# A two-layer streaming encoder step: the first loads in another order, and the order tables drawn anew

**Profile.** How to read it: one execution, slowest core, us unless ns; L and a number is a source line. 1 busy time by engine, 2 the same in 40 slices (tenths; PEclk the granted TensorE clock), 3 DMA queues, 4 the chain that set the end, 5 groups by cost and what they waited for, 6 DMA issues and landing times.

```text
span 729.0 us, 20842 instructions; the slowest of 8 cores (719.5 to 729.0 us)
## 1 busy us (share of the span) xinstructions
PE 653.7 (90%) x8308; PEld 485.0 (67%) x8393; DVE 532.9 (73%) x1260; ACT 475.1 (65%) x929; POOL 338.2 (46%) x398
## 2 busy tenths in 40 slices
PE   0377877999999999999899899999999999999976
PEld 0255656678788788778687567667676667675744
DVE  0278777999999999998887756856685686556434
ACT  2257685779979999867579656546746756464331
POOL 7166566686887685679643641314061035010010
PEclk9997998999999999999999999999999999999999
DMA  8997413344730451211879674235434422343312
GB/s 157 189 169 107 94 41 80 125 135 160 138 108 2 144 150 73 80 60 31 197 157 193 222 184 132 66 115 178 126 137 132 158 82 76 123 145 126 107 33 73
DMA packets 37847, 87.57 MB, mean 120 GB/s; under 512 B 7279, under 2 KB 12655, under 8 KB 36086
## 3 DMA queue, kind: packets, MB, share of 16 engines
...
q0 software_dynamic: 4912, 18.23, 16.0%
...
## 4 chain that ended last, share of the span: by engine, by line
PE 54%; DMA 12%; DVE 11%; POOL 8%; ACT 7%; issue 6%; SPq 1%; POOLq 0%; DVEq 0%; ACTq 0%
PE psb L643 17%; PE psb L638 10%; PE psb L668 6%; PE psb L1004 5%; DMA t_xb<-xp 3%; DVE t_EA L1389 3%; DMA t_EA<-xp 2%; PE psb L1069 2%; DMA t_EA<-hd 2%; POOL t_thp L1741 2%; DMA t_catA<-cd 2%; PE psb L868 1%; DMA hd<-t_hx 1%; DMA t_EA<-bnd 1%; ACT t_EA L1140 1%
## 5 line engine op out<-in xcount | busy, mean ns | idle before, releaser
L1389 DVE SCALAR_TENSOR_TENSOR t_EA<-psb,t_par,t_EA 128x256 f32<-128x256 f32 x288 | 118.4, 474 | 12.0 <-ACT t_EA L1140 11.3
L668 PE MATMUL psb<-t_EA,t_Wab 128*128 128x259 bf16 x768 | 100.8, 281 | 1.8 <-DVE t_EE L1526 1.0
L1741 POOL TENSOR_TENSOR t_thp<-t_thp,t_EA 128x512 f32<-128x512 f32 (+1 forms) x54 | 63.9, 1184 | 49.4 <-ACT t_thp L1147 48.7
L668 PEld LDWEIGHTS psb<-t_EA,t_Wab 128*128 128x128 bf16 x768 | 73.5, 100 | 17.1 <-DVE t_EE L1526 1.4
L643 PE MATMUL psb<-t_Wab,t_EA 128*128 128x512 bf16 (+3 forms) x392 | 81.2, 349 | 4.0 <-DVE t_qnb L1405 0.9
L1762 POOL TENSOR_SCALAR t_rst<-t_st 128x1 f32<-128x1 f32 (+1 forms) x17 | 3.8, 221 | 146.5 <-ACT t_EA L1308 79.9
L638 PE MATMUL psb<-t_EA,t_Wab 128*128 128x128 bf16 (+1 forms) x1088 | 65.5, 218 | 0.8 <-DVE t_EA L1459 0.6
L638 PE MATMUL psb<-t_xb,t_Wab 128*128 128x128 bf16 (+1 forms) x1088 | 64.0, 217 | 1.7 <-DVE t_DT L1651 1.7
L638 PEld LDWEIGHTS psb<-t_xb,t_Wab 128*128 128x128 bf16 x1088 | 60.4, 98 | 5.2 <-issue 2.7
L638 PEld LDWEIGHTS psb<-t_EA,t_Wab 128*128 128x128 bf16 x1088 | 61.8, 98 | 2.8 <-DVE t_EA L1459 0.8
L643 PE MATMUL psb<-t_Wab,t_xb 128*128 128x512 bf16 (+1 forms) x252 | 60.1, 379 | 3.7 <-DVE t_DT L1651 1.8
...
## 6 DMA issues: line engine op xcount, KB each, us to landing
...
```

Of the source, the lines that this page charges most:

```text
L668: i = on.at(e.matmul(bank[b][:, 0:259], lhsT=WC(c)[:, j, k, :], rhs=XT[u % 2][:, k, :], start=(k == 0), stop=(k == 7)))
L1389: on.at(e.scalar_tensor_tensor(out=yv[k % 4], in0=bank[bk][:, r:r + 256], scalar=w, in1=yv[k % 4], op0=ALU.mult, op1=ALU.add)).then_inc(dv ...
L1741: on.at(e.tensor_tensor(out=pair_of(thp[:], W), in0=pair_of(thp[:], W), in1=pair_of(yv2(k), W), op=ALU.mult)).then_inc(pool_silu)
```

**Starting point.**

| what | us |
|---|---|
| time, median of 3 runs | 732.66 (729.12 to 732.87) |
| span of the profiled execution (core 6, the slowest) | 729.0 |
| spans of the eight cores | 719.5 to 729.0 |
| PE busy | 653.7 (90%) |
| DVE busy | 532.9 (73%) |
| ACT busy | 475.1 (65%) |
| POOL busy | 338.2 (46%) |

**Reference program.**

```python
def ab_layer(h, ...):                        # layer 0, prompt and sample
    z = rms_norm(h, norm_g) @ w_in           # w_in: 1024 x 3336
    a_q, a_k, a_v, a_g, b_qkv, b_g, b_beta, b_alpha = split_cols(z, AB_WIDTHS)
    q = rms_norm(a_q.reshape(Bn, T, 8, 64), q_norm)
    k = rms_norm(a_k.reshape(Bn, T, 2, 64), k_norm)
    o_a = swa_prompt(...) or swa_sample(...) # windowed attention with sinks
    o_a = o_a * silu(a_g)
    c, new_hist = causal_conv(b_qkv, conv_hist, conv_w)   # 3 x 512 channels, 4 taps, silu
    bq, bk, bv = jnp.split(c, 3, axis=-1)
    o_b, s_new = gated_delta_rule(l2_norm(bq), l2_norm(bk), bv, beta, g, s0, chunk)
    o_b = rms_norm(o_b, o_norm) * silu(b_g)
    return h + concatenate([o_a, o_b]) @ w_out

def pool_layer(h, ...):                      # layer 1
    z = rms_norm(h, norm_g) @ w_in
    # trailing means over 2, 4, 8, 16 tokens, a product per group, scale
    return h + (mixed * silu(gate)) @ w_out
```

**Modification.** The tables of all five engines are new: the same tasks, in another order, and with other banks. Nothing else differs. Up to where the first work begins:

```diff
 ORDER_PE (its first words)
-NB.0:0 PQ.0:1 NB.1:2 NB.2:3 PC.0.0.0:4 PC.1.0.0:5 MX:6 PC.1.0.1:7 PC.1.0.2:0 PC.1.0.3:2 PK.0:4 PK.1:3 PQ.1:5 PQ.2:7 PC.0.1.0:0
-PC.1.1.0:2 PK.2:1 PC.1.1.1:0 AT.0:4 MY:5 PC.1.1.2:3 AS.0.0.0:6 DT.0.0:5 AS.0.0.1:4 AS.0.0.2:2 AS.0.0.3:0 AS.0.0.4:5 PC.1.1.3:6
+NB.0:7 NB.1:2 NB.2:5 PC.0.0.0:3 PC.1.0.0:1 PC.1.0.1:6 PC.1.0.2:0 PC.1.0.3:4 PC.0.1.0:5 PC.1.1.0:3 PC.1.1.1:1 PC.1.1.2:4 PC.1.1.3:6
+PC.0.2.0:0 PC.1.2.0:2 DT.0.0:5 PC.1.2.1:7 PC.1.2.2:3 PQ.0:1 PK.0:4 PQ.1:6 PC.1.2.3:0 MX:2 PK.1:7 MY:5 PQ.2:3 AT.0:5 G.0.0:1 PK.2:6
...
 ORDER_POOL
-LD.5 NA.0 LD.12 LD.13 LD.2 LD.1 LD.7 LD.0 LD.6 LD.3 LD.8 LD.4 NA.1 NA.2 HO.0.0 CB.0.0.0 CB.0.0.1 CB.1.0.0 PK.0 PK.1 HO.0.1 NA.3 CB.1.0.1
-CB.0.1.0 LD.9 LD.10 CB.0.1.1 MZ PK.2 CB.1.1.0 HA.2 HO.0.2 CB.1.1.1 CB.0.2.0 DY3.0 CB.0.2.1 NA.4 DK.0.0 L1.0 LD.11 CB.1.2.0 CB.1.2.1 NA.5
+LD.13 LD.7 LD.12 NA.0 LD.2 LD.0 LD.1 NA.1 LD.3 NA.2 HO.0.0 LD.4 LD.5 CB.0.0.0 LD.6 LD.9 CB.0.0.1 CB.1.0.0 HO.0.1 CB.1.0.1 CB.0.1.0
+CB.0.1.1 NA.3 HO.0.2 CB.1.1.0 LD.11 CB.1.1.1 CB.0.2.0 CB.0.2.1 LD.8 PK.0 PK.1 LD.10 MZ PK.2 NA.4 CB.1.2.0 DY3.0 DK.0.0 HA.2 NA.5 KD.0.0
...
 ORDER_SP
-LI.0 LI.3 LI.7 LI.2 LI.6 LI.4 LI.5 LI.1 NA.1 NA.2 HO.0.2 NA.3 NA.4 MX PK.0 LI.8 SW CB.2.1.3 NA.5 CB.2.0.3 AC.0 SK.0 NA.6 SK.1 SK.3 SK.2
+LI.3 LI.7 LI.0 LI.1 LI.2 LI.4 NA.1 LI.6 LI.5 NA.2 NA.3 LI.8 MX NA.4 SW PK.0 AC.0 NA.5 NA.6 SK.0 CB.2.0.3 SK.1 CB.2.1.3 CB.2.2.3 AC.2 SK.2
...
```

More of the change, by code:

```diff
@@ L54 @@
[L54 to L57, removed]
@@ new lines @@
+LR.0.2:1 PK.3:6 AV.1.0:3 PC.2.0.2:0 PC.2.0.3:4 LX.0.2:25 PQ.4:1 LR.0.4:5 AV.1.1:0 PC.2.1.0:4 LX.0.4:50 PC.2.1.1:2 LR.0.8:5 PK.4:6
+AS.2.0.0:0 LX.0.8:00 DT.1.0:5 DT.1.1:3 AS.2.0.1:0 DW.0.0:4 PC.2.1.2:2 AV.2.0:0 AC.0:7 PC.2.1.3:1 G.2.0:3 PC.2.2.0:6 G.1.1:5 SW:17 DY2.1:4
+PC.2.2.1:2 AS.2.1.0:4 DG.1.0:3 SK.0:4 NB.5:1 G.2.1:7 AT.3:0 DV.1:2 AS.2.1.1:4 DG.1.1:3 PC.2.2.2:5 DK.1.0:21 AS.3.0.0:3 DK.1.1:04 NB.6:2
+PC.2.2.3:6 AS.3.0.1:4 AS.3.1.0:7 PQ.5:1 SK.1:3 AS.3.1.1:6 AT.4:4 L1.1:5 AC.1:0 PK.5:3 AV.2.1:5 SK.2:4 LR.1.2:2 PQ.6:7 AS.4.0.0:2 AC.2:6
@@ new lines @@
+AV.3.0:0 LX.1.2:42 AS.4.0.1:5 LR.1.4:6 PC.3.0.0:0 LX.1.4:56 SK.3:2 LR.1.8:4 PC.3.0.1:2 LX.1.8:41 PC.3.0.2:6 PC.3.0.3:5 LR.1.16:4 AV.3.1:0
+PC.3.1.0:3 LX.1.16:21 PC.3.1.1:4 SO:2 G.3.0:1 LR.1.32:5 PC.3.1.2:2 LX.1.32:60 AV.4.0:5 PK.6:6 LC1.1:3 PC.3.1.3:4 LC2.1:5 G.4.0:3 DT.2.0:0
+DW.1.0:1 DW.1.1:5 PC.3.2.0:4 PC.3.2.1:7 AS.4.1.0:5 DT.2.1:0 SA.1.0:16 G.3.1:2 AT.5:7 AC.3:1 AS.4.1.1:4 SB.1.0:51 PC.3.2.2:3 AV.4.1:0
+G.4.1:4 NB.7:1 DY2.2:0 NB.8:5 DG.2.0:2 DG.2.1:7 PC.3.2.3:0 AS.5.0.0:6 AS.5.0.1:1 AS.5.1.0:5 DK.2.0:67 SA.1.1:12 PQ.7:5 AS.5.1.1:0 AT.6:3
@@ new lines @@
+AV.5.0:2 DK.2.1:17 PC.4.0.0:6 PC.4.0.1:4 L1.2:0 SB.1.1:71 AS.6.0.0:3 G.5.0:0 AS.6.0.1:7 LR.2.2:1 PK.7:3 LX.2.2:27 PC.4.0.2:6 LR.2.4:2
+AS.6.1.0:1 DV.2:7 AV.5.1:4 PC.4.0.3:2 AS.6.1.1:1 PC.4.1.0:7 LX.2.4:51 PC.4.1.1:3 PC.4.1.2:5 LR.2.8:1 AT.7:6 G.6.0:2 LX.2.8:41 PC.4.1.3:6
+AC.4:4 OC.0.0:0 PQ.8:7 AS.7.0.0:1 LR.2.16:3 PK.8:2 PC.4.2.0:1 PC.4.2.1:0 LX.2.16:45 G.5.1:3 LR.2.32:4 PC.4.2.2:2 LX.2.32:65 AV.6.0:4
+AC.5:7 DT.3.0:6 PC.4.2.3:3 LC1.2:0 G.6.1:4 NB.9:1 LC2.2:5 NB.10:0 AV.6.1:7 AS.7.0.1:3 DW.2.0:5 G.7.0:2 DW.2.1:3 PC.5.0.0:7 OC.1.0:0
@@ new lines @@
+PC.5.0.1:1 SA.2.0:56 PC.5.0.2:3 AS.7.1.0:5 PC.5.0.3:4 AS.7.1.1:7 DT.3.1:1 PQ.9:0 SB.2.0:72 AC.6:1 PK.9:6 PC.5.1.0:3 PC.5.1.1:4 PC.5.1.2:5
+AT.8:7 G.8.0:2 O.0.0:3 DY2.3:4 PC.5.1.3:1 DG.3.0:6 DG.3.1:4 G.7.1:0 DK.3.0:72 AS.8.0.0:4 PQ.10:3 AV.7.0:4 AS.8.0.1:2 DK.3.1:16 AV.7.1:5
+AS.8.1.0:7 AS.8.1.1:4 DV.3:2 AT.9:6 L1.3:7 PC.5.2.0:5 AC.7:1 LR.3.2:7 PC.5.2.1:4 SA.2.1:67 AV.8.0:1 LX.3.2:26 AS.9.0.0:7 AS.9.0.1:0
+SB.2.1:12 NB.11:6 LR.3.4:7 AS.9.1.0:1 G.8.1:0 LX.3.4:71 PC.5.2.2:2 LR.3.8:7 AV.8.1:4 AS.9.1.1:5 PC.5.2.3:1 NB.12:7 LX.3.8:46 PK.10:5
@@ new lines @@
+LR.3.16:4 G.9.0:7 LX.3.16:64 LR.3.32:6 AC.8:4 PC.6.0.0:2 PC.6.0.1:6 LX.3.32:13 PC.6.0.2:0 LC1.3:5 PC.6.0.3:1 DT.4.0:4 LC2.3:3 PQ.11:5
+DW.3.0:3 PC.6.1.0:6 AV.9.0:3 DW.3.1:1 PC.6.1.1:2 DT.4.1:0 G.10.0:4 AV.9.1:1 AT.10:3 G.9.1:7 PK.11:4 PC.6.1.2:1 PC.6.1.3:6 AS.10.0.0:3
+AS.10.0.1:2 G.10.1:0 NB.13:7 NB.14:3 PC.6.2.0:1 AS.10.1.0:4 AS.10.1.1:5 AT.11:7 DY2.4:2 PC.6.2.1:6 PK.12:4 AV.10.0:5 DG.4.0:2 PC.6.2.2:3
+PC.6.2.3:5 DG.4.1:7 PQ.12:2 G.11.0:1 AC.9:7 PC.7.0.0:6 PC.7.0.1:0 PQ.13:7 AS.11.0.0:5 AS.11.0.1:2 AS.11.1.0:1 AV.10.1:3 PK.13:5
@@ new lines @@
+AS.11.1.1:2 AT.12:6 DK.4.0:40 DK.4.1:12 PC.7.0.2:3 AV.11.0:4 AC.10:0 AS.12.0.0:6 AS.12.0.1:1 AS.12.1.0:2 PC.7.0.3:0 L1.4:1 AV.11.1:6
+O.0.1:4 LR.4.2:2 PQ.14:1 LX.4.2:42 AS.12.1.1:0 PC.7.1.0:3 LR.4.4:7 PC.7.1.1:6 LX.4.4:02 PK.14:7 AC.11:5 PC.7.1.2:4 LR.4.8:2 PC.7.1.3:3
+LX.4.8:56 PC.7.2.0:2 AV.12.0:0 DV.4:5 PC.7.2.1:6 G.12.0:3 G.11.1:4 PC.7.2.2:0 PC.7.2.3:5 NB.15:2 AT.13:4 G.12.1:6 NB.16:3 AS.13.0.0:4
+AS.13.0.1:5 AS.13.1.0:0 AV.12.1:2 AS.13.1.1:4 AV.13.0:5 PC.8.0.0:3 LR.4.16:0 PC.8.0.1:4 OC.1.1:1 PC.8.0.2:7 LX.4.16:25 PC.8.0.3:0 O.1.0:1
@@ new lines @@
+AT.14:5 PQ.15:2 PK.15:1 PQ.16:3 LR.4.32:4 SA.3.0:60 O.1.1:7 AC.12:4 AV.13.1:0 AS.14.0.0:1 OC.2.0:6 SB.3.0:42 O.2.0:5 PC.8.1.0:2 PC.8.1.1:0
+PK.16:5 G.13.0:7 G.14.0:4 PC.8.1.2:0 PC.8.1.3:1 AS.14.0.1:6 AS.14.1.0:2 PC.8.2.0:7 SA.3.1:63 PC.8.2.1:5 G.13.1:4 LX.4.32:60 PC.8.2.2:1
+AT.15:7 AS.14.1.1:6 G.14.1:2 SB.3.1:40 PC.8.2.3:7 LC1.4:5 O.2.1:3 AS.15.0.0:0 G.15.0:6 AV.14.0:4 AS.15.0.1:7 AC.13:2 AS.15.1.0:5 OC.2.1:1
+LC2.4:0 AT.16:7 AS.15.1.1:3 AV.14.1:2 G.16.0:4 AV.15.0:1 AV.15.1:2 DT.5.0:0 DW.4.0:5 DT.5.1:7 DW.4.1:3 AS.16.0.0:6 AS.16.0.1:2 O.3.0:1
@@ new lines @@
+O.3.1:0 AC.14:2 G.15.1:5 AV.16.0:2 SA.4.0:06 G.16.1:7 OC.3.0:6 DY2.5:3 AS.16.1.0:4 O.4.0:1 AS.16.1.1:6 DG.5.0:3 SB.4.0:14 DG.5.1:0
+DK.5.0:32 O.4.1:1 DK.5.1:04 O.5.0:6 E2.0:4 L1.5:2 O.5.1:3 EU.0.0:4 LR.5.2:5 SA.4.1:02 EU.0.1:1 E2.1:7 LX.5.2:03 OC.3.1:4 DV.5:1 LR.5.4:6
+SB.4.1:20 EG.0.0:7 EP.0.0:2 LX.5.4:05 EG.0.1:6 LR.5.8:2 EU.1.0:7 LX.5.8:35 O.6.0:2 LR.5.16:5 EP.0.1:1 EM.0.0:4 LX.5.16:30 EM.0.1:1
+LR.5.32:6 EU.1.1:3 LX.5.32:64 O.6.1:7 LC1.5:6 EO.0.0:1 LC2.5:4 E2.2:6 DT.6.0:0 DT.6.1:3 DW.5.0:1 EO.0.1:5 DW.5.1:2 EU.2.0:7 EG.1.0:0
@@ new lines @@
+OC.4.0:3 EP.1.0:5 EG.1.1:1 EP.1.1:3 O.7.0:0 EM.1.0:7 EG.2.0:1 DY2.6:0 SA.5.0:26 DG.6.0:4 EM.1.1:0 EG.2.1:3 DG.6.1:7 DK.6.0:54 EU.2.1:0
+SB.5.0:61 O.7.1:3 DK.6.1:25 E2.3:1 AV.16.1:6 EP.2.0:4 EO.1.0:3 L1.6:2 EO.1.1:7 LR.6.2:1 EP.2.1:0 EU.3.0:2 OC.4.1:3 LX.6.2:61 EM.2.0:4
+EU.3.1:0 AC.15:6 EM.2.1:1 EG.3.0:3 EP.3.0:6 SA.5.1:54 EO.2.0:2 LR.6.4:7 EO.2.1:3 LX.6.4:67 SB.5.1:42 E2.4:5 O.8.0:1 EM.3.0:3 LR.6.8:7
+EG.3.1:2 LX.6.8:71 EU.4.0:5 DV.6:1 O.8.1:6 EP.3.1:7 LR.6.16:0 EU.4.1:4 LX.6.16:07 EG.4.0:3 LR.6.32:0 E2.5:5 AC.16:1 EG.4.1:6 OC.5.0:5
@@ new lines @@
+EM.3.1:2 LX.6.32:47 EU.5.0:0 LC1.6:1 EO.3.0:7 LC2.6:4 EO.3.1:5 O.9.0:3 DT.7.0:4 OC.5.1:1 DW.6.0:2 DW.6.1:5 DT.7.1:0 EG.5.0:6 EP.4.0:2
+O.9.1:4 EG.5.1:0 EU.5.1:3 DY2.7:7 O.10.0:1 SA.6.0:40 O.10.1:7 EM.4.0:0 EP.4.1:5 SB.6.0:42 E2.6:1 EP.5.0:6 EM.4.1:7 DG.7.0:5 EP.5.1:3
+DG.7.1:0 EU.6.0:1 DK.7.0:27 DK.7.1:45 EO.4.0:6 EG.6.0:3 EO.4.1:7 SA.6.1:56 EG.6.1:1 L1.7:6 EM.5.0:3 EU.6.1:4 LR.7.2:2 EP.6.0:0 OC.6.0:7
+EM.5.1:3 LX.7.2:62 EP.6.1:4 SB.6.1:57 LR.7.4:0 EO.5.0:3 LX.7.4:62 O.11.0:1 LR.7.8:4 EO.5.1:7 LX.7.8:35 EM.6.0:4 E2.7:7 LR.7.16:2 O.11.1:3
@@ new lines @@
+EU.7.0:0 OC.6.1:5 EM.6.1:4 LX.7.16:21 EU.7.1:7 EG.7.0:3 LR.7.32:6 EP.7.0:4 EP.7.1:1 EG.7.1:7 LX.7.32:05 EO.6.0:6 DV.7:2 LC1.7:3 O.12.0:0
+LC2.7:1 EO.6.1:7 DT.8.0:0 DT.8.1:5 DW.7.0:4 E2.8:3 EM.7.0:1 DW.7.1:4 O.12.1:2 EU.8.0:3 EG.8.0:6 EP.8.0:4 EM.7.1:2 EU.8.1:1 SA.7.0:30
+EG.8.1:2 SB.7.0:65 DY2.8:0 EO.7.0:7 EO.7.1:3 E2.9:5 DG.8.0:7 EM.8.0:4 SA.7.1:62 EP.8.1:0 EU.9.0:1 DK.8.0:45 EM.8.1:3 EG.9.0:7 DG.8.1:5
+EU.9.1:4 DK.8.1:10 EO.8.0:6 EP.9.0:1 L1.8:0 SB.7.1:35 EO.8.1:4 E2.10:2 EG.9.1:5 LR.8.2:0 EU.10.0:3 OC.7.0:1 LX.8.2:64 EP.9.1:2 EU.10.1:5
@@ new lines @@
+LR.8.4:3 O.13.0:0 EM.9.0:4 LX.8.4:16 EM.9.1:7 EG.10.0:2 LR.8.8:6 O.13.1:4 EP.10.0:0 E2.11:1 LX.8.8:72 DV.8:6 EO.9.0:5 LR.8.16:4 EM.10.0:7
+EO.9.1:0 EU.11.0:6 LX.8.16:20 EP.10.1:5 EP.11.0:6 EG.10.1:3 LR.8.32:0 OC.7.1:1 EG.11.0:5 O.14.0:1 LX.8.32:32 EM.10.1:4 LC1.8:7 EU.11.1:0
+EO.10.0:4 LC2.8:2 EO.10.1:6 EM.11.0:0 E2.12:4 DW.8.0:3 O.14.1:5 SA.8.0:16 EG.11.1:4 EP.11.1:6 SB.8.0:71 EU.12.0:0 DW.8.1:2 EG.12.0:1
+SA.8.1:56 EU.12.1:7 SB.8.1:24 EM.11.1:3 EG.12.1:1 OC.8.0:3 EO.11.0:5 O.15.0:2 O.15.1:3 E2.13:0 EO.11.1:6 OC.8.1:0 EP.12.0:2 EP.12.1:4
@@ L107 @@
+EU.13.0:3 EM.12.0:5 O.16.0:7 EM.12.1:0 O.16.1:1 EO.12.0:5 EO.12.1:3 EP.13.0:5 EU.13.1:2 EG.13.0:4 EP.13.1:0 E2.14:2 EG.13.1:1 EM.13.0:3
+EU.14.0:7 EM.13.1:0 EG.14.0:4 EO.13.0:7 EO.13.1:5 E2.15:1 EU.14.1:2 EU.15.0:5 EG.14.1:4 EU.15.1:1 EP.14.0:6 EP.14.1:0 EG.15.0:3 EM.14.0:6
+EM.14.1:7 E2.16:2 EG.15.1:4 EU.16.0:5 EU.16.1:3 EP.15.0:5 EO.14.0:6 EP.15.1:2 EO.14.1:4 EP.16.0:3 EM.15.0:0 EM.15.1:7 EG.16.0:2 EG.16.1:1
+EP.16.1:3 EO.15.0:0 EM.16.0:2 EO.15.1:1 EM.16.1:6 EO.16.0:4 EO.16.1:5
 """
 ORDER_ACT = """
-NA.0 NB.0 PQ.0 NA.1 NA.2 NB.1 NB.2 PC.0.0.0 CA.0.0.0 CA.0.0.1 CA.0.0.2 CB.0.0.0 CA.0.0.3 CA.1.0.0 CA.1.0.1 CB.0.0.1 CA.1.0.2 CA.1.0.3
@@ new lines @@
+CB.1.2.0 PQ.2 MW AT.0 G.0.0 PK.2 AS.0.0.0 AS.0.0.1 AS.0.0.2 AS.0.0.3 AS.0.0.4 DY1.0 AS.0.1.0 NB.3 AS.0.1.1 DY3.0 G.0.1 AS.0.1.2 AS.0.1.3
```

(31 more changed lines are left out.)

210 lines of the change are left out of this document (64 added, 146 removed).

**Predicted.** The prediction took the start as bound by loads and the middle, 150 to 300 us, as at PE's limit. From 732.7 us it took 9 us kept gain and added 1 us for redrawn tables: about 725 us, range 715 to 736.

**After the run.** Change in run time: +3.0%.

The new kernel is slower: 754.2 us (median of 4 runs, 751.1 to 758.4) against 732.8 us, a ratio of 1.0296 with a 95% interval of 1.0261 to 1.0331.

A forecast was written before the change was run, and what follows sets the result against it.

The forecast's parts named there:

- The first step: Kernel start: x of tiles 0 to 2 and constants load first, so transposes and first convolution products start 12 to 14 us sooner.
- The gain kept from it: Of the earlier start, 4 to 5 us are left for later c1, c2, q, kv and gates; about 9 us kept.
- The step that failed: Rest of the kernel: redrawn tables may move it a few microseconds either way, counted as 1 us lost.
- The premise beside it: 150 to 300 us: PE busy 145.16 of 150 us, at its limit, so a start gain should arrive at the end.
- The way to the other side: Late q, kv and caches hold first units' attention and delta rule; more PE waits mid-kernel: about 737 us, slower chance 0.15.

**Why the prediction was wrong.**

**The main cause.** The redrawn order tables moved weight loads of the second layer into the busiest DMA stretch of the kernel, and put stores and reads of SyncE behind commands that wait. Half of layer 1's output weights (1 MB) is issued at 438 us instead of 254 us, the first megabyte of layer 1's input weights that could be issued at 348 us is issued at 398 us, and SyncE's first stores of layer 0's output, which went out from 299 us on before, stand until 370 us behind a reload that waits 18.5 us for PE and a store that waits 4.5 us for POOL, while the DMA engines idle (share 0.01 from 350 to 360 us). Then everything comes at once: a 128 KB store lands 21.6 us after its issue, a 128 KB gate read takes 20.3 us, and PE loses 13.2 us of work from 340 to 460 us. With these two load commands put back alone the kernel took 738.7 us (ratio 1.0126), with four commands of SyncE moved ahead as well 733.1 us (1.0034), against 754.2 us for the change (1.0296) and 732.8 us before. The two parts add up: the four SyncE commands alone gave 6.3 us, and 5.6 us on top of the early loads (5.3 and 6.7 us by the ratios).

On why a small store suffers from large weight loads of another engine, the traces show the landing times: a median of 19.5 us for the two 128 KB stores that SyncE issues just behind POOL's first weight load, and 3.0 us where they and two reads are moved ahead of it and the loads stay as late. The page "DMA: Bandwidth & Descriptors" of the Trainium skill, section "Issuing engines are not separate DMA queues", says that transfers started by the scalar, sync or GpSimd engine run on the same 16 DMA engines and interleave, whoever started them. The traces agree with it: the store that took 21.6 us was on SyncE's queue and the weight loads beside it on POOL's.

**The first step was right.** The change issues x and the constants ahead of most weights. The prediction said that the first transposes and convolution products start 12 to 14 us sooner, because x and the constants come first. They started 15.5 us sooner (17.8 against 33.3 us), a little more than forecast.

**The gain kept from it was too large.** The prediction kept 9 us. The trace shows a lead of 2.5 to 3.9 us at 111 to 175 us; in six more kernels with the same start the lead at the attention output of tile 1 (at about 145 us) was 4.4 to 7.4 us, so executions differ here, and none reaches 9. The rest was given back in the first 100 us. PE waited 6.3 us there for blocks of the convolution's weights and 4.6 us for the next groups. The new tables also put the normalising of tile 3 behind attention of the sample: its x was taken up at 34.0 us instead of 48.1 us, and normalised only at 76.0 us instead of 52.3 us. The granted clock was 0.67 from 60 to 80 us, after a stretch with PE busy about 7 of 10 us (0.84 in the same window before). No run took these three apart. Kernels made of the new start and the old rest, and the other way round, took 739.5 and 765.3 us; both are 6 to 8 us late at the first mark behind the place where their halves meet (the attention output of the sample tile), so the worth of the start at the end of the kernel was not measured by itself.

**The step that failed** is the term "the redrawn tables may move the rest by a few microseconds either way, which I count as 1 us lost". It measured as about 28 us lost: the new kernel was 3.9 us ahead at 145 us and 24.4 us behind at the last output (both in the profiled executions). The term rests on no reading of the tables beyond their first words. Most tasks did move by a few places only, but the full tables show the exception: the load of half of layer 1's output weights stands 70 places later in POOL's table, while no other word of POOL moved by more than 19. The profile of before showed the stretch where it would land: the DMA row of the page reads 8, 7, 9, 6, 7 in the slices from 346 to 437 us. The premise beside it is that the middle of the kernel runs at its limit, so that a gain at the start must arrive at the end. It describes the kernel before from 150 to 300 us (PE busy 145.2 of 150 us; 140.1 in the new kernel), and leaves out the turn between the layers, where late transfers stopped PE.

**The way to the other side** was named in direction only. The prediction put it at 737 us, by late q, kv and caches that hold attention and delta rule up, and by a few more waits in the middle. Attention of the first tiles came 2.5 to 3.9 us earlier, and the new start with the old later tables took 739.5 us and not 754, so the late loads are not the cause. More waits in the middle there were (PE busy 5.1 us less from 150 to 300 us), but those that cost most were for DMAs, at about 400 and 440 us.

**What stays open.** Between 261 and 352 us the lead of 3 to 4 us is lost. From 150 to 340 us PE waits longer for raw values (2.9 us against none) and the output weights of layer 0 are issued at 219 us instead of 183 us, but no run took these apart. Nor is the last 0.34% assigned, and more than that lies behind it: the kernel with all six commands moved was 7.4 us ahead at 145 us, 2.6 us ahead at 350 us and 4.8 us behind at the last output, so some 12 us are lost on the way that these commands do not explain. The other half of layer 1's output weights, issued at 430 us instead of 392 us, was not put back by itself. That swapping the tail of SyncE's table gave 770.0 and 782.4 us is measured; which words of it cost that was not looked for.
